# The triangular inverse of RWKV's chunk: its transpose made by VectorE's block transposition instead of TensorE products

**Trace summary.** How to read it: one execution, slowest core, us unless ns; L and a number is a source line. 1 busy time by engine, 2 the same in 40 slices (tenths; PEclk the granted TensorE clock), 3 DMA queues, 4 the chain that set the end, 5 groups by cost and what they waited for, 6 DMA issues and landing times.

```text
span 1286.8 us, 27073 instructions
## 1 busy us (share of the span) xinstructions
PE 1229.0 (96%) x10557; PEld 1098.7 (85%) x10557; DVE 920.9 (72%) x1477; ACT 716.3 (56%) x1109; POOL 131.5 (10%) x161
## 2 busy tenths in 40 slices
PE   7989999899999999998999989899999999999996
PEld 6979888789999999997988878887888788788785
DVE  7576755666555557857675565588989989998996
ACT  6633345234433334472434534577877878777784
POOL 1021310210000000102121012001010110101010
PEclk9999999789999999999999988999999999999998
DMA  8321331155445443242133106389979979997992
GB/s 295 120 85 46 111 106 35 73 198 188 150 152 168 152 147 132 75 134 70 54 119 107 35 23 232 122 292 330 341 256 356 323 263 344 324 354 253 358 323 104
DMA packets 63835, 236.35 MB, mean 184 GB/s; under 512 B 7536, under 2 KB 7760, under 8 KB 63088
## 3 DMA queue, kind: packets, MB, share of 16 engines
q1 hardware_dynamic: 60960, 221.51, 49.1%
q0 software_dynamic: 2336, 12.81, 2.7%
q10 hardware_dynamic: 432, 0.52, 0.1%
HBM read 225.41 MB, written 8.09 MB: 181 GB/s over the span
## 4 chain that ended last, share of the span: by engine, by line
PE 82%; DVE 10%; ACT 4%; issue 4%; DMA 0%; DVEq 0%; ACTq 0%
PE bank L619 12%; PE bank L621 11%; PE bank L620 11%; PE bank L1409 8%; PE bank L1386 6%; PE bank L1388 6%; PE bank L1387 6%; PE bank L613 3%; PE bank L1306 2%; DVE wlo L1981 2%; ACT whi L1472 2%; PE bank L813 1%; PE bank L802 1%; PE bank L809 1%; PE bank L1351 1%
## 5 line engine op out<-in xcount | busy, mean ns | idle before, releaser
L1472 ACT ACTIVATE whi<-wraw 128x1024 fp32r<-128x1024 f32 x407 | 428.8, 1059 | 354.7 <-PE bank L621 292.5
L1981 DVE TENSOR_TENSOR wlo<-wraw,whi 128x1024 fp32r<-128x1024 f32 x407 | 501.4, 1245 | 170.4 <-ACT whi L1472 162.9
L619 PE MATMUL bank<-hh,whi 128*128 128x320 f32 x576 | 189.1, 328 | 12.6 <-DVE Dx L2095 6.4
L621 PE MATMUL bank<-hh,wlo 128*128 128x320 f32 x576 | 180.5, 313 | 0.0
L620 PE MATMUL bank<-hl,whi 128*128 128x320 f32 x576 | 180.5, 313 | 0.0
L1386 PE MATMUL bank<-whi,hh 128*128 128x512 f32 (+1 forms) x384 | 147.4, 384 | 3.4 <-DVE wlo L1981 2.9
L1388 PE MATMUL bank<-wlo,hh 128*128 128x512 f32 (+1 forms) x384 | 143.5, 374 | 0.0
L1387 PE MATMUL bank<-whi,hl 128*128 128x512 f32 (+1 forms) x384 | 143.3, 373 | 0.0
L619 PEld LDWEIGHTS bank<-hh,whi 128*128 128x128 f32 x576 | 110.3, 191 | 23.9 <-issue 7.9
L619 PE MATMUL bank<-rawh,whi 128*128 128x320 f32 x384 | 119.8, 312 | 0.5 <-DVE rawl L2538 0.3
L621 PE MATMUL bank<-rawh,wlo 128*128 128x320 f32 x384 | 118.9, 310 | 0.0
(11 more groups left out here) (427 smaller groups left out, 2084.4 us busy)
## 6 DMA issues: line engine op xcount, KB each, us to landing
wraw<-in_w SPq DMA_DIRECT2D x410, 512.0 KB, 5.0
smb<-in_s_ssm POOLq DMA_DIRECT2D x2, 1536.0 KB, 8.0
out_o_ssm<-smb POOLq DMA_DIRECT2D x2, 1536.0 KB, 7.2
cst<-in_consts SPq DMA_DIRECT2D x1, 2097.0 KB, 13.3
srw<-in_s_rwkv POOLq DMA_DIRECT2D x2, 768.0 KB, 5.9
out_o_rwkv<-srw POOLq DMA_DIRECT2D x2, 768.0 KB, 3.7
x<-in_x SPq DMA_DIRECT2D x2, 640.0 KB, 4.9
cBs<-cB SPq DMA_DIRECT2D x16, 80.0 KB, 2.1
```

The costliest lines, as they stand in the source:

```text
L619: mm(out, hi, rh, start=first, stop=False)
L621: return mm(out, lo, rh, start=False, stop=last)
L1472: af(whi[:, ring % HI, :], wraw[:, POS[ring], :], ACT.Copy).then_inc(S("slot_hi"), 1)
L1981: tt(wlo[:, POS[ring], :], wraw[:, POS[ring], :], whi[:, ring % HI, :].bitcast(F32), ALU.subtract).then_inc(S("slot_split"), 1)
```

**Timings so far.**

| what | before |
| --- | --- |
| median of 3 runs | 1290.33 us (1289.66 to 1293.23) |
| profiled execution | 1288.66 us, span 1286.8 us |
| TensorE busy | 1229.0 us, 96% |
| VectorE busy | 920.9 us, 72% |
| ScalarE busy | 716.3 us, 56% |
| chain that ended last | PE 82%, DVE 10%, ACT 4%, issue 4% |
| inverse, TensorE, first and last start | 82.7 to 663.4 us (one stretch in each layer) |

**Reference program.**

```python
def rwkv7_recurrence(r, decay, k, v, kk, a, S0):
    def step(S, inp):
        r_t, w_t, k_t, v_t, kk_t, a_t = inp
        sa = jnp.einsum('bhvk,bhk->bhv', S, -kk_t)
        S = (S * w_t[:, :, None, :] + sa[..., None] * (kk_t * a_t)[:, :, None, :]
             + v_t[..., None] * k_t[:, :, None, :])
        return S, jnp.einsum('bhvk,bhk->bhv', S, r_t)
...
c = h @ w_in                        # 1: one projection for the three groups
ya, sh, Sa = rwkv7_mixer(ca, ...)   # 2: uses the recurrence above
x = x + concat([ya, yb, yc]) @ w_out
x = x + swiglu(h, ...)              # or the top 2 of 8 experts
```

**Change tried.** The transposed copy comes from VectorE's transposition, which works on 32x32 blocks each by itself. While the blocks joined so far are at most 32 rows, the matrix is block diagonal in those blocks, and the transposition of blocks is that of the whole. So TensorE's product of Wm with the identity goes away, and in every level but the last only one of the two half products is made (TM's); VectorE then transposes TM into TT. The last level makes TT's half alone, as before. VectorE's steps go from 13 to 18 in blocks 0 and 1 (7 to 9 in block 2), and the fixed orders are refitted to the new counts: the step that held the product with the identity leaves PE_TURNS, and a step of VectorE is put behind the additions.

```diff
@@ -173,13 +173,13 @@
 PE_TURNS = """
-    in in in in in in in in prep in in in in in in in prep in in in prep in in in in in inv2 inv1 inv0 in inv1 inv2
-    inv0 in inv2 in prep inv2 inv0 inv1 in in inv1 inv0 inv2 prep inv1 in inv0 inv2 in inv1 inv0 cb2 cb2 sS sS sS
+    in in in in in in in in prep in in in in in in in prep in in in prep in in in in in inv2 inv1 inv0 in in inv2 in
+    prep inv2 inv0 inv1 in in inv1 inv0 inv2 prep inv1 in inv0 inv2 in inv1 inv0 cb2 cb2 sS sS sS inv0 in inv0 in
...
 DVE_TURNS = """
-    inv0 inv1 in inv1 inv0 inv2 inv0 inv2 in inv2 in prep inv0 inv1 inv2 in inv2 inv0 inv1 conv conv conv conv inv1
-    in conv conv inv0 inv2 conv conv inv1 inv0 inv2 in conv inv0 conv conv conv cb2 cb2 inv1 inv0 inv0 inv0 in inv1
+    inv0 inv1 in inv1 inv0 inv2 inv0 inv2 in inv2 in prep inv0 inv1 inv2 in inv2 inv2 inv0 inv1 conv conv conv conv
+    inv1 inv1 in conv conv inv0 inv0 inv2 conv conv inv1 inv0 inv2 in conv inv0 inv0 conv conv conv cb2 cb2 inv1
...
@@ -207,17 +207,17 @@
 
 def inv_pe(l, b, n):
 
-    return 2 * LEVELS[b] * l + n
+    return (2 * LEVELS[b] - 1) * l + n
 
 
 def inv_dve(l, b, n):
 
-    return (2 * LEVELS[b] + 1) * l + n
+    return 3 * LEVELS[b] * l + n
 
 
 def inverted(l, b):
 
-    return inv_dve(l, b, 2 * LEVELS[b] + 1)
+    return inv_dve(l, b, 3 * LEVELS[b])
 
 
 def reads_at(l, b, n):
@@ -785,33 +785,23 @@
                             m = mm(B[A_BANK[b]][r, (c * TA + t) * CH:(c * TA + t + 1) * CH], aa[r, t, cs], X2[r, t, cs],
                                    start=True, stop=True)
                 m.then_inc(S(f"inv_pe{b}"), 1)
-                yield
-                pe.wait_ge(S(f"inv_dve{b}"), inv_dve(l, b, 2))
-                for k in range(3):
-                    if INV_BANK[b] == A_BANK[k]:
-                        pe.wait_ge(S(f"inv_dve{k}"), inv_dve(l, k, 1))
-                for h in heads:
-                    for r in map(o64, range(2)):
-                        m = mm(B[bk][r, h * CH:(h + 1) * CH], Wm[r, b, h, :], C("i64", rows=r), start=True, stop=True)
-                m.then_inc(S(f"inv_pe{b}"), 1)
                 for q in range(1, LEVELS[b]):
                     yield
-                    pe.wait_ge(S(f"inv_dve{b}"), inv_dve(l, b, 2 * q + 1))
+                    pe.wait_ge(S(f"inv_dve{b}"), inv_dve(l, b, 3 * q + 1 if q == 1 else 3 * q))
+                    for k in range(3):
+                        if q == 1 and INV_BANK[b] == A_BANK[k]:
+                            pe.wait_ge(S(f"inv_dve{k}"), inv_dve(l, k, 1))
                     for h in heads:
                         for r in map(o64, range(2)):
                             m = mm(B[bk][r, h * CH:(h + 1) * CH], A[r, b, h, :], TM[r, b, h, :], start=True, stop=True)
                     m.then_inc(S(f"inv_pe{b}"), 1)
                     yield
-                    pe.wait_ge(S(f"inv_dve{b}"), inv_dve(l, b, 2 * q + 2))
-                    if q < LEVELS[b] - 1:
-                        for h in heads:
-                            for r in map(o64, range(2)):
-                                mm(B[bk][r, h * 32:(h + 1) * 32], TT[r, b, h, :], half1(Wm[r, b, h, :], q, 0),
-                                   start=True, stop=True)
+                    pe.wait_ge(S(f"inv_dve{b}"), inv_dve(l, b, 3 * q + 2))
+                    last = q == LEVELS[b] - 1
                     for h in heads:
                         for r in map(o64, range(2)):
-                            m = mm(B[bk][r, (nch * TA + h) * 32:(nch * TA + h + 1) * 32], Wm[r, b, h, :],
-                                   half1(TT[r, b, h, :], q, 1), start=True, stop=True)
+                            weights, half = (Wm, half1(TT[r, b, h, :], q, 1)) if last else (TT, half1(Wm[r, b, h, :], q, 0))
+                            m = mm(B[bk][r, h * 32:(h + 1) * 32], weights[r, b, h, :], half, start=True, stop=True)
                     m.then_inc(S(f"inv_pe{b}"), 1)
 
             def reads(l, b):
@@ -2220,23 +2210,26 @@
                 tt(Wm_, A_, rep(lev[:, 0, :], n), ALU.mult).then_inc(S(f"inv_dve{b}"), 1)
                 yield
                 v.wait_ge(S(f"inv_dve{b}"), inv_dve(l, b, 2))
-                tt(TT_, Wm_, i64, ALU.add)
-                yield
-                v.wait_ge(S(f"inv_pe{b}"), inv_pe(l, b, 2))
-                tt(TM_, b64(bk, n), i64, ALU.add).then_inc(S(f"inv_dve{b}"), 1)
+                tt(TT_, Wm_, i64, ALU.add).then_inc(S(f"inv_dve{b}"), 1)
+                yield
+                v.wait_ge(S(f"inv_dve{b}"), inv_dve(l, b, 3))
+                v.transpose(TM_, TT_).then_inc(S(f"inv_dve{b}"), 1)
                 for q in range(1, LEVELS[b]):
+                    last = q == LEVELS[b] - 1
+                    mt = TT_ if last else TM_
+                    yield
+                    v.wait_ge(S(f"inv_pe{b}"), inv_pe(l, b, 2 * q))
+                    tt(Wm_, b64(bk, n), rep(lev[:, q, :], n), ALU.mult).then_inc(S(f"inv_dve{b}"), 1)
                     yield
                     v.wait_ge(S(f"inv_pe{b}"), inv_pe(l, b, 2 * q + 1))
-                    tt(Wm_, b64(bk, n), rep(lev[:, q, :], n), ALU.mult).then_inc(S(f"inv_dve{b}"), 1)
-                    yield
-                    v.wait_ge(S(f"inv_pe{b}"), inv_pe(l, b, 2 * q + 2))
-                    v.wait_ge(S(f"inv_dve{b}"), inv_dve(l, b, 2 * q + 1))
-                    for mt, odd in ((TM_, 0), (TT_, 1)):
-                        if odd or q < LEVELS[b] - 1:
-                            got = B[bk][:, odd * n * 32:(odd + 1) * n * 32].rearrange("p (x s) -> p x s", s=1 << q)
-                            part = mt.rearrange("p h (a o s) -> p (h a) o s", o=2, s=1 << q)[:, :, odd, :]
-                            m = tt(part, part, got, ALU.add)
-                    m.then_inc(S(f"inv_dve{b}"), 1)
+                    v.wait_ge(S(f"inv_dve{b}"), inv_dve(l, b, 3 * q + 2))
+                    got = B[bk][:, 0:n * 32].rearrange("p (x s) -> p x s", s=1 << q)
+                    part = mt.rearrange("p h (a o s) -> p (h a) o s", o=2, s=1 << q)[:, :, 1 if last else 0, :]
+                    tt(part, part, got, ALU.add).then_inc(S(f"inv_dve{b}"), 1)
+                    if not last:
+                        yield
+                        v.wait_ge(S(f"inv_dve{b}"), inv_dve(l, b, 3 * q + 3))
+                        v.transpose(TT_, TM_).then_inc(S(f"inv_dve{b}"), 1)
 
             def reads(l, b):
```

More of the change, by code:

```diff
@@ L175 @@
 PE_TURNS = """
-    in in in in in in in in prep in in in in in in in prep in in in prep in in in in in inv2 inv1 inv0 in inv1 inv2
-    inv0 in inv2 in prep inv2 inv0 inv1 in in inv1 inv0 inv2 prep inv1 in inv0 inv2 in inv1 inv0 cb2 cb2 sS sS sS
[L178 to L182, removed]
+    in in in in in in in in prep in in in in in in in prep in in in prep in in in in in inv2 inv1 inv0 in in inv2 in
+    prep inv2 inv0 inv1 in in inv1 inv0 inv2 prep inv1 in inv0 inv2 in inv1 inv0 cb2 cb2 sS sS sS inv0 in inv0 in
+    inv0 inv1 sS inv0 dt tok2 inv1 inv0 tok2 inv1 in inv0 dt in in in tok2 in in inv1 rw2 in in rw2 inv1 in in inv1
+    nS in cb0 nS rw2 in nS rw2 in rw2 in mb0 cb0 cb0 in tok0 in tok0 mb0 in in rt0 rw2 mb0 rt0 in in mb0 in mb0 tok0
+    in rw0 mb1 rw0 in in rw0 rw0 mb1 rw0 mb1 rt0 rw0 mb1 rw0 rw0 cb1 rw0 mb1 cb1 cb1 rw0 tok1 mb2 tok1 tok1 rw0 rt0
+    rt0 rw1 mb2 rt0 rw1 mb2 rw1 rw1 rt1 mb2 rt1 rw1 rt1 rt1 rw1 rt1 mb2 rt1 rw1 rw1 rw1 rt2 rw1 rt2 rw1 rt2 out out
+    rt2 out rt2 rt2
 """
@@ L192 @@
     prep in in in in in in in prep in in in in in in prep in in in prep in prep prep in prep prep in inv2 inv1 in
-    inv0 inv1 in inv1 inv0 inv2 inv0 inv2 in inv2 in prep inv0 inv1 inv2 in inv2 inv0 inv1 conv conv conv conv inv1
-    in conv conv inv0 inv2 conv conv inv1 inv0 inv2 in conv inv0 conv conv conv cb2 cb2 inv1 inv0 inv0 inv0 in inv1
[L195 to L200, removed]
+    inv0 inv1 in inv1 inv0 inv2 inv0 inv2 in inv2 in prep inv0 inv1 inv2 in inv2 inv2 inv0 inv1 conv conv conv conv
+    inv1 inv1 in conv conv inv0 inv0 inv2 conv conv inv1 inv0 inv2 in conv inv0 inv0 conv conv conv cb2 cb2 inv1
+    inv1 inv0 inv0 inv0 inv0 in inv1 conv conv dt conv conv inv0 inv0 dt inv1 inv1 dt dt dt dt dt dt inv0 inv1 dt dt
+    dt inv0 dt dt in conv conv conv conv in conv conv conv conv in conv conv inv1 inv1 conv conv rw2 in xs inv1 inv1
+    in xs nS nS rot xs nS cb0 nS rw2 in nS nS rw2 in cb0 cb0 mb0 in rot rot mb0 rt0 rt0 in in in in rw2 mb0 rw2 mb0
+    rw2 mb0 mb0 mb0 mb0 mb0 mb0 rw0 mb1 rw0 mb0 rw2 mb1 rw0 mb1 mb1 mb1 mb1 mb1 mb1 rw0 cb1 cb1 cb1 mb1 mb1 rw0 mb1
+    mb2 rw0 rt0 rw0 rw0 rt0 rw0 rw1 mb2 rt0 rt0 mb2 mb2 rt0 rw1 rt1 rt1 mb2 mb2 mb2 rw1 rt1 rt1 mb2 mb2 rt1 rt1 rw1
+    mb2 rt1 out out rt2 rt2 rw1 rw1 rw1 rw1 rw1 rt2 rt2 rt2 rt2 rt2 rt2
 """
```

**Outcome.** Change in run time: -0.26%.

The changed kernel takes 1287.57 us (median of 22 runs, 1283.12 to 1290.64), the kernel before 1290.73 us in the same runs (22, 1286.38 to 1298.33). The ratio is 0.9974, with a 95% interval of 0.9964 to 0.9984: 3.2 us faster, where 14 us had been forecast, and outside the range of 1271 to 1284 us.

The account below looks back on a forecast made before the run. TensorE was taken to bound the kernel where the inverse runs. Removed products save 15.4 us, a wait of 2 us may go too, less 1 to 2 us for fixed chains: 1276.5 us, between 1271 and 1284 us.

Parts of the forecast that it names:

- They share TensorE with the input projection, which always has a next slot to fill in, so a product taken away should bring everything behind it forward.: TensorE in the inverse stretches: input projection fills free slots, so removing products moves later work forward; 7.7 us a layer.
- The 1.0 us that TensorE waited for Wm ahead of the product with the identity may go too.: TensorE's wait for the mask Wm before the identity product: may vanish, 2 us in both layers.
- 528 records at 0.029 us, 15.4 us: Inverse products on TensorE: 264 records removed a layer, 60 identity and 204 half products; 15.4 us in both layers.
- at the full granted clock: TensorE where the inverse runs: busy 32.24 of 35 us and 48.75 of 50 us, at full clock.
- some 2 us more, on an engine with over 12 us idle in each stretch: VectorE in each layer: transpositions about 6.2 us, less dropped additions about 1.45 us together by the prediction; idle time absorbs it.
- so it is mostly hidden: VectorE's transposition, taken as 0.55 us: follows the addition while TensorE multiplies TM by A, so mostly hidden.
- I take off 1 to 2 us: Deduction from the 15.4 us: TensorE meets fixed VectorE and ScalarE chains sooner, and transpositions precede weight splits; 1 to 2 us.
- The rival that was named: VectorE's transposition costs about 2 us, some 17 us more a layer, time about 1300 us; chance of slower 0.05.

**Why the prediction was wrong.**

**The main cause.** The change takes 15.4 us of small products off TensorE and gets 3.2 us, because the shorter products meet a VectorE that runs a fixed order with long unbroken runs of work ahead of some hand-overs. In the two profiled executions, whose spans differ by 2.6 us, 7.2 us are lost as TensorE's idle time and 5.6 us as slower products, at a lower granted clock. That the load of VectorE decides is shown by a pair of runs: with three of the four convolution taps nearly left out on VectorE, the kernel before stays at 1290.12 us and the changed one falls to 1279.38 us. The change alone is then worth 10.7 us (9.0 us by the ratios) instead of 3.2 us, with the same products gone from TensorE. How the load acts is shown only in part. In that pair, again by one profiled execution of each, TensorE's busy time falls by 15.8 us instead of 9.8, while its idle time still rises by 6.4 us instead of 7.2. So most of what came back came as faster products, with the mean clock over all runs at 0.9722 instead of 0.9684 (0.9712 for the kernel before with the cut), and little of it as less waiting.

**"They share TensorE with the input projection, which always has a next slot to fill in, so a product taken away should bring everything behind it forward."** This step failed. The order on each engine is fixed, so TensorE can't take a later slot while it waits; it stands. Its idle time rose by 7.2 us, from 57.8 to 65.0, while its busy time fell by 9.8 us; the difference is the 2.6 us between the two profiled spans. From 60 to 226 us and from 580 to 740 us, one stretch around each layer's inverse, TensorE's waits for other engines add up to 12.3 and 12.2 us, where they had been 8.9 and 8.0 us: 7.6 us more. In layer 0 the waits for TM's addition (0.9 us) and for the mask Wm at 109 us (0.7 us) are new.

**"The 1.0 us that TensorE waited for Wm ahead of the product with the identity may go too."** It didn't: a wait of 1.3 us for the first transposition took its place in each layer.

**What was removed, 528 records at 0.029 us, 15.4 us, with TensorE "at the full granted clock".** The count was exact. The length was nearly right: it is that of the half products, and the 64x64 products of the same chain take 0.035 us a record (36 in 1.26 us), 0.7 us more for the 120 of the identity; with room on VectorE the busy time fell by 15.8 us. What failed is that the clock would stay as it was, a term put at nothing without a reason. Busy time fell by 9.8 us only, and 5.6 us came back as slower running: the granted clock of the profiled execution went from 0.974 to 0.969. With two levels, the share of time at the lower one is twice what the mean lacks to 1. That is (0.031 x 1284.2 - 0.026 x 1286.8) x 2 = 12.7 us more at 1.2 instead of 2.4 GHz, which can cost at most half of that, 6.4 us. Over all runs the means are 0.9726 and 0.9684, which is 10.6 us more at the lower level by the same sum, with the two medians. In the stretch 118 to 124 us the mean was 0.72, after TensorE had run 64x64 products and waited 0.93 us. The Trainium skill (TensorE: Matmul & The Clock Gate, "Part 1: The HAM clock gate") says that the clock has these two levels and follows how busy TensorE has recently been; with the change, a lower clock did come with more idle time. The other runs speak against idle time as the whole reason. With the dropped half products put back, idle time was back at 58.3 us, and the mean clock stayed at 0.9683; that kernel took 1294.31 us, and its loss lies in slower products and not in waits. With the convolution cut, idle time was 61.8 us, and the clock was 0.9722. Shortening the transpositions alone hardly raised it (0.9695). So the lower clock came with the changed steps of the inverse on a full VectorE, and how the one brings the other is open.

**"some 2 us more, on an engine with over 12 us idle in each stretch", "so it is mostly hidden".** This step failed, and it is the one that hid the main cause. The share of idle time is an average over the stretch. At 104 to 109 us VectorE worked without a gap, and the mask for the next product came last. A transposition took 0.578 us, close to the 0.55 us assumed, and by the lengths in the trace 24 transpositions (13.0 us) less 24 dropped additions (8.9 us) come to 4.1 us in both layers, as forecast (nine half additions went in a layer and not eight, the ninth a short one); that size was right. What a VectorE operation costs was not: with the 18 transpositions inside the levels cut to 32 columns (0.211 us each) the kernel took 1283.08 us, 3.5 us less by the ratios against the kernel before, for 6.2 us less VectorE work.

**"I take off 1 to 2 us", for fixed chains met sooner.** The direction was right and the size off: 12.2 us of the 15.4 were lost. Room on VectorE gave 7.5 us back by the medians (10.7 less 3.2) and 5.7 us by the ratios. The rest stays lost even then, with 6.4 us more idle time. The wait for the first transposition, which that cut doesn't touch, is little of it, as 1.3 us a layer took the place of 1.0 us. What makes up the remainder was not measured.

**The rival that was named** (a transposition of 2 us, time 1300 us) didn't come: a transposition took 0.578 us, and the time stayed on the faster side. Its length still costs something, as the short transpositions show.

**Could a better order have kept it?** One other order was tried, with inverse steps ahead of convolution steps at two places and the first steps of the short sequences' block drawn together. It took 1288.85 us (0.9981 to 1.0005 of the kernel before). The waits that it was aimed at went, and others took their place; idle time fell by 3.3 us, but TensorE's busy time rose by 7.2 us at the lowest mean clock of all kernels, 0.9663. Other orders were not tried.

**What to carry to other kernels.**

Where two engines hand work back and forth in a fixed order, a saving on the busier one can be worth much less than its length (here 3.2 of 15.4 us), and how much less depends on the load of the other: look not only at the idle share of the other engine but at the length of its unbroken runs of work ahead of each hand-over. If the handed-over step (here the mask Wm) comes after foreign work (here the taps of a convolution), taking time from the first engine turns into waiting. Count also the granted clock: here slower products took nearly as much of the saving as waiting did, and relieving the other engine gave back mostly the former. Compare TensorE's busy time and its idle time separately, and not the total alone.

**What the runs showed of the hardware that was not expected.**

The change moved two taps of the convolution on VectorE onto a GpSimd operation that they had missed before. In order of time in the changed kernel:

```profile
96.46 2.25 POOL L2810 TENSOR_TENSOR X<-X,Dx 128x960 f32<-128x960 f32 x1 [1.79 <-ACT Dx L1604]
96.64 3.05 DVE L2100 SCALAR_TENSOR_TENSOR cvx<-stage,par,cvx 128x344 f32<-128x344 f32 x2
```

The two taps take 3.05 us instead of 1.18 us in the kernel before, where they ended at 99.12 us, as the GpSimd operation began. The mean of one tap in layer 0 is 0.693 us instead of 0.607 us; over both layers the 42 taps are 3.6 us longer, nearly as much as the 4.1 us that the transpositions add. It stays so with the taps cut to 8 columns: two of them take 2.44 us beside the same operation.

```profile
97.92 2.44 DVE L2100 SCALAR_TENSOR_TENSOR cvx<-stage,par,cvx 128x8 f32<-128x8 f32 x2
98.08 2.25 POOL L2810 TENSOR_TENSOR X<-X,Dx 128x960 f32<-128x960 f32 x1 [1.79 <-ACT Dx L1604]
```

So one of the taps waits until GpSimd has ended, however short it is itself. The Trainium skill (SBUF — State Buffer, "Who interferes with whom") says that VectorE's second port pair is shared with GpSimd and is an exclusive lock; these rows agree. In the run with the taps cut and the transpositions short, the two taps had ended before the same operation began, in both layers; in layer 0:

```profile
96.99 0.48 DVE L2100 SCALAR_TENSOR_TENSOR cvx<-stage,par,cvx 128x8 f32<-128x8 f32 x2
97.90 2.25 POOL L2810 TENSOR_TENSOR X<-X,Dx 128x960 f32<-128x960 f32 x1 [2.16 <-ACT Dx L1604]
```

There they take 0.48 us again. That kernel was 2.1 us faster by the medians (3.0 us by the ratios) than the one with the taps cut alone, for this and for 6.2 us of shorter transpositions together. No run moved the GpSimd operation away alone, so its share in the 12.2 us was not measured. It was there in the faster kernel with only the convolution cut, too.
